# A projection whose high and low weight halves go through TensorE in one 512-column product

**Trace summary.** The page is one execution under the profiler, slowest core; times in us unless marked ns, Lnnn a source line. Parts: engine busy times, 40 slices in busy tenths (PEclk is TensorE's granted clock), DMA queues, the critical chain, the costliest instruction groups (busy, mean ns, idle before and its releaser), DMA issues.

```text
span 1040.5 us, 27298 instructions
## 1 busy us (share of the span) xinstructions
PE 992.5 (95%) x11204; PEld 855.0 (82%) x11204; DVE 663.9 (64%) x982; ACT 462.3 (44%) x912; POOL 282.6 (27%) x293
## 2 busy tenths in 40 slices
PE   5899999999999999999999998999988999999997
PEld 5898779987778888988889987888776888887786
DVE  5648365644665547765557722787778877787387
ACT  5522213221222222332212323776788877887353
POOL 2300000000000001111011110441286666666497
PEclk9999999999999999999999999999999999999999
DMA  6367698697988788779778786866544242521443
GB/s 233 113 243 268 199 348 341 235 349 299 353 328 312 316 309 326 281 328 373 308 301 306 284 284 188 237 150 146 129 102 99 75 102 63 111 60 52 142 164 141
DMA packets 121473, 234.02 MB, mean 225 GB/s; under 512 B 60552, under 2 KB 91272, under 8 KB 103952
## 3 DMA queue, kind: packets, MB, share of 16 engines
q1 hardware_dynamic: 96016, 209.33, 58.4%
q10 hardware_dynamic: 25344, 23.08, 6.5%
HBM read 204.52 MB, written 27.86 MB: 223 GB/s over the span
## 4 chain that ended last, share of the span: by engine, by line
PE 76%; DVE 7%; POOL 6%; issue 5%; ACT 4%; DMA 1%; ACTq 1%; DVEq 0%; POOLq 0%; SPq 0%
PE bank L881 28%; PE bank L868 8%; PE bank L945 7%; PE bank L988 6%; PE bank L1732 6%; PE bank L1239 5%; PE bank L1215 4%; PE bank L1192 4%; PE bank L973 3%; DVE pr L1476 2%; PE bank L1254 1%; PE bank L1170 1%; DVE om L1487 1%; POOL o_nat L1907 1%; POOL m_stat L1894 1%
## 5 line engine op out<-in xcount | busy, mean ns | idle before, releaser
L881 PE MATMUL bank<-w_hi,hT_hi 128*128 128x256 f32 (+1 forms) x896 | 259.8, 290 | 3.5 <-DVE hT_lo L615 3.1
L881 PE MATMUL bank<-w_hi,hT_lo 128*128 128x256 f32 (+1 forms) x896 | 253.1, 282 | 0.6 <-issue 0.6
L881 PE MATMUL bank<-w_lo,hT_hi 128*128 128x256 f32 (+1 forms) x896 | 253.2, 283 | 0.0
L881 PEld LDWEIGHTS bank<-w_hi,hT_hi 128*128 128x128 f32 x896 | 170.8, 191 | 8.4 <-DVE hT_lo L615 5.1
L881 PEld LDWEIGHTS bank<-w_hi,hT_lo 128*128 128x128 f32 x896 | 170.7, 191 | 0.8 <-issue 0.8
L881 PEld LDWEIGHTS bank<-w_lo,hT_hi 128*128 128x128 f32 x896 | 171.0, 191 | 0.1
L531 ACT ACTIVATE u_out<-bank 128x256 f32<-128x256 f32 x112 | 42.9, 383 | 260.2 <-PE bank L881 259.7
L725 DVE STREAM_TRANSPOSE k_buf<-k_buf 128x2048 f32<-128x2048 f32 x64 | 145.6, 2294 | 3.5 <-DMA k_buf<-in_cache_sb_k 3.3
L1597 POOL TENSOR_TENSOR pr<-pr,om 128x1023 f32<-128x1023 f32 (+3 forms) x64 | 94.5, 1485 | 65.5 <-DVE om L1487 49.2
L1215 PE MATMUL bank<-ident,pr 128*128 128x128 f32 x576 | 86.1, 277 | 5.2 <-POOL pr L1597 2.7
L1239 PE MATMUL bank<-pT,v_nat 128*64 128x128 f32 x1152 | 85.6, 280 | 0.0
(11 more groups left out here) (217 smaller groups left out, 1947.9 us busy)
## 6 DMA issues: line engine op xcount, KB each, us to landing
k_buf<-in_cache_fox_k SPq DMA_DIRECT2D x32, 1024.0 KB, 9.3
v_ring<-in_cache_fox_v SPq DMA_DIRECT2D x32, 1024.0 KB, 8.8
k_buf<-in_cache_sb_k SPq DMA_DIRECT2D x32, 1024.0 KB, 10.1
v_ring<-in_cache_sb_v SPq DMA_DIRECT2D x32, 1024.0 KB, 8.7
w_raw<-in_w_in SPq DMA_DIRECT2D x14, 1024.0 KB, 8.4
out<-u_out ACTq DMA_DIRECT2D x72, 128.0 KB, 5.3
q_scratch<-u_out ACTq DMA_DIRECT2D x64, 128.0 KB, 5.8
k_nat<-out SPq DMA_DIRECT2D x32, 256.0 KB, 4.1
```

The lines of the kernel that those rows point to most:

```text
L881: mm = pe.matmul(bank[:, U + i % 2, w_cols(c)], a[:, k, hcols(s)], b[c % 2][:, k, w_cols(c)], start=(k == 0 and n == 0), stop=(k == KD - 1 ...
```

**Old kernel.**

| what | us |
|---|---|
| median of three runs (1043.2 to 1044.78) | 1043.31 |
| the profiled execution, its own time | 1042.21 |
| span of its profile | 1040.5 |
| TensorE busy | 992.5 |
| VectorE busy | 663.9 |
| ScalarE busy | 462.3 |
| GpSimd busy | 282.6 |

**Reference program.**

```python
h = rmsnorm(x, norm_g)
u = jnp.einsum("btd,de->bte", h, w_in)     # 1152 tokens x 1024 -> 4104 columns
# u is split into q, k, v and gate of the forgetting and of the stick-breaking group
# (512 columns each) and 8 forget columns; k and v are outputs too
oa = fox_attend(...)                       # softmax with forget bias, 8 heads of 64
ob = sb_attend(...)                        # stick-breaking: sigmoid times a product scan over the keys, 8 heads
y = rmsnorm(x + concat(rmsnorm(oa) * silu(za), rmsnorm(ob) * silu(zb)) @ w_out, final_norm_g)
```

**Change tried.** For chunks 2 to 15, in the pieces that are not crosswise (94 of the 144), the high part of a tile is multiplied by the high and the low weights in one product of 2 x 256 columns that fills a whole bank; the low part's product with the high weights is added into the first half, as before. The two halves of the bank are then added by a VectorE reduction that writes the piece into the ring, in place of ScalarE's copy. High and low weights become two views of one tile, at the same addresses as before. ScalarE still issues the store of every piece, after the piece is in the ring.

```diff
-        w_hi, w_lo, w_raw = [], [], []
+        w_hi, w_lo, w_raw, w_both = [], [], [], []
         for i in range(2):
             at, wide = AT_W + 8 * KD * NCOL * i, NCOL + H * i
-            w_hi.append(place(at, f"w_hi{i}", [P, KD, wide], F32R))
-            w_lo.append(place(at + 4 * KD * wide, f"w_lo{i}", [P, KD, wide], F32R))
+            w_both.append(place(at, f"w_both{i}", [P, 2, KD, wide], F32R))
+            w_hi.append(w_both[i][:, 0])
+            w_lo.append(w_both[i][:, 1])
...
+        def halved(i):
+
+            return i // T >= 2 and not crosswise(i)
...
-                act.activation(u_out[:, r % UO, :], bank[:, U + i % 2, 0:NCOL], ACT.Copy).then_inc(u_moved, 1)
+                if not halved(i):
+                    act.activation(u_out[:, r % UO, :], bank[:, U + i % 2, 0:NCOL], ACT.Copy).then_inc(u_moved, 1)
                 act.wait_ge(u_moved, i + 1)
                 act.dma_start(piece_rows(i // T, TILES[i % T]), u_out[:, r % UO, :]).then_inc(u_stored[r % UO], 16)
...
             def piece(i):
+                if halved(i):
+                    dve.wait_ge(u_ready, i + 1)
+                    dve.wait_ge(u_moved, i)
+                    ring_free(dve, RING[i])
+                    dve.tensor_reduce(u_out[:, RING[i] % UO, :], bank[:, U + i % 2, :].rearrange("p (a e) -> p e a", a=2),
+                                      AX.X, ALU.add).then_inc(u_moved, 1)
...
+                if halved(i):
+                    out = bank[:, U + i % 2, :]
+                    for k in range(KD):
+                        pe.matmul(out.rearrange("p (a e) -> p a e", a=2), hT_hi[:, k, hcols(s)], w_both[c % 2][:, :, k, 0:NCOL],
+                                  start=(k == 0), stop=(k == KD - 1), skip_group_check=True)
+                        mm = pe.matmul(out[:, 0:NCOL], hT_lo[:, k, hcols(s)], w_hi[c % 2][:, k, 0:NCOL], start=False,
+                                       stop=(k == KD - 1), skip_group_check=True)
+                    mm.then_inc(u_ready, 1)
+                    return
```

**After the run.** Slower: a run takes 2.5% more time than it did.

| kernel | median us | runs | span of the profiled execution |
|---|---|---|---|
| before | 1044.05 | 4 (1043.20 to 1047.48) | 1040.5 |
| with the change | 1070.37 | 4 (1069.73 to 1072.48) | 1068.2 |

The ratio is 1.0247, 95% interval 1.0226 to 1.0268: slower by 26.3 us.

The account below looks back on a forecast made before the run. The prediction took TensorE, streaming one product after another, to bound the kernel where the change acts. Its terms summed as 1043.3 - 13 + 25 + 6 = 1061 us, range 1046 to 1073.

Parts of the forecast that it names:

- 13 us saved by the wide products: TensorE, 94 changed pieces: one wide product for two narrow ones saves 0.018 us, over 8 k about 13 us.
- 25 us lost in the stick-breaking units: Eight stick-breaking units: TensorE loses 3.1 us in each, waiting for a bank and for the probabilities, 25 us in all.
- 6 us lost elsewhere: Forgetting units and splitting of weights, which also hold VectorE: an estimated 6 us added.
- 0.217 us a wide product: Crosswise 512-column products: 23 of them fill 5.00 us, 0.217 us each, against 0.235 us for two narrow ones.
- 3.1 us a unit forecast: Each stick-breaking unit: about 1.8 us lost at the bank and another 1.3 us at the probabilities.
- 1.8 were forecast: Stick-breaking unit: reduction behind VectorE's scan ends near 392.4, TensorE wants the bank at 390.6: about 1.8 us lost.
- 1.3 were forecast: Stick-breaking unit: probabilities ready near 399.2, TensorE comes at 397.9: another 1.3 us lost.
- The 399.2 us: Time the probabilities are ready, after the late reduction, ScalarE's second sigmoid (1.9 us) and GpSimd's product (3.81 us).
- The way named as strongest for a gain: Other work of TensorE covers the late reductions and the 13 us stay: 1031 us; chance of faster 0.10.

**Why the prediction was right, and where its terms were off.**

The forecast was 1061 us, made of 13 us saved by the wide products, 25 us lost in the stick-breaking units and 6 us lost elsewhere; measured were 1070.37 us, in its range of 1046 to 1073. The cause was right; that the total came out this near is in part luck, since errors in its terms offset each other.

**The main cause was the one forecast.** A piece's move went from an engine that was free when the piece was done to one that works through its queue in order and is then inside a long instruction; with two banks for the pieces, TensorE can't go on. Shown by runs: the move to VectorE alone, with the old products, cost 30.7 us (1074.79 against 1044.13). With the wide products but ScalarE's copy (of half the bank, the other half left out) the kernel took 1035.19 us, so in the changed kernel the moves cost 1070.37 - 1035.19 = 35.2 us. Putting back only the 8 pieces that stand behind a scan brought it to 1049.44, which is 20.9 of the 35.2 us. Putting back 21 pieces, those behind scans, behind the forgetting units' score maxima and in the steps of the weight splits, brought it to 1040.48: another 9.0 us. The other 73 moves, though they keep VectorE busy for 0.68 us each, cost 5.3 us at most, and about 2 us of that (21/94 of 8.9) is only the saving that the 21 narrow pieces give up.

**Saved: 13 us forecast, 8.9 us measured.** By the interval of the run with ScalarE's copy (ratio 0.9873 to 0.9925) the saving is between 7.8 and 13.3 us, so the timed runs alone do not exclude 13. The price behind it was misread all the same: 0.217 us a wide product, taken as 23 products in a window of 5 us. The window counts a product that was already under way at its start. Two starts of the crosswise products in the timeline of the kernel before:

```profile
240.06 0.40 PE L868 MATMUL bank<-hT_hi,w_hi 128*128 128x512 f32 x1
...
244.64 0.39 PE L868 MATMUL bank<-hT_lo,w_hi 128*128 128x512 f32 x1
```

They are 20 distances apart: 4.58 / 20 = 0.229 us, so a wide product saves 0.2352 - 0.229 = 0.006 us against two narrow ones (0.1176 us each), and 752 of them 4.7 us. The trace agrees: where two pieces follow one another without other work, a piece takes 2.86 us before and 2.80 with the wide products and ScalarE's copy (half the time from first to last start, medians of 18 such stretches each), 0.05 us less, or some 5 us for 94. The spans of these two profiled executions differ by 6.0 us (1040.5 and 1034.5). What makes up the rest of the 8.9 us was not located; single runs of the kernel before lie between 1042.49 and 1048.27 us.

**Lost at the scans and probabilities: 3.1 us a unit forecast, about 2 us in a unit without a split.** In five of the eight stick-breaking units TensorE waited 1.21 to 1.31 us for the bank where 1.8 were forecast (in another 0.81), and where it waited for the probabilities, 0.66 to 0.76 us where 1.3 were forecast. The ingredients were right (4.46 us scan, 0.68 us reduction, ScalarE's sigmoid behind it); in the first unit TensorE wanted the bank 5.9 us after its first product behind the scores (387.06 to 392.93, where its idle time began) and not 5.5 as forecast, and the reduction was over 7.2 us after that product (394.22) and not 7.3. The 399.2 us at which the forecast has the probabilities ready does not follow from the durations it names: 392.4 (the end of the late reduction) + 1.9 (ScalarE's second sigmoid) + 3.81 (GpSimd's product) is 398.1. In the trace GpSimd's product ended 6.59 us after the reduction (394.22 to 400.81), that is 0.9 us more than sigmoid and product take, for the store's issue, two small operations and the hand-overs; 392.4 + 6.59 is 399.0, so the time was about right and its working was not. From one unit's scores to the next, the changed kernel took 1.3 to 2.5 us longer than the one with the wide products and ScalarE's copy in four of the seven distances, and 9.8, 3.6 and 3.3 us longer in the first, fifth and sixth, where a split came in the way.

**Lost elsewhere: 6 us forecast, and this was the term that was too small.** The weight splits were taken for a small addition, but in two stick-breaking units one stands ahead of a reduction for which TensorE then waits long. (In the sixth unit another one costs a wait of 0.62 us.) In the first unit the split comes one step after the scan's: ScalarE's half stands behind its second sigmoid, which stands behind the late reduction; VectorE waits 4.28 us for it, its own half takes 4.46 us, and TensorE stands idle for 6.26 us. From these scores to the next unit's took 40.3 us, against 30.8 before (384.59 to 415.37, now 386.58 to 426.89). In the fifth unit the split stands between scan and reduction, and TensorE waits 3.37 us. In the forgetting unit whose split falls into the step after the scores, the probabilities came 2.57 us late. The kernel before has the first unit's split in the same place, right behind the scan, and so the forecast could have priced it from its trace; TensorE has no recorded wait there, and the pieces were ScalarE's to move:

```profile
392.78 5.10 DVE L623 TENSOR_TENSOR w_lo<-w_raw,w_hi 128x2048 fp32r<-128x2048 f32 x1 [1.12 <-ACT w_hi L502]
```

By the runs, the 8 moves behind scans cost 20.9 us (the fifth unit's split with them) where the forecast had 25 for the stick-breaking units, and all other moves 14.3 us where it had 6.

**Not forecast: the clock after the longer waits.** After the waits of 6.26, 3.37 and 2.57 us the granted clock was 0.54 (400 to 405 us), 0.70 (535 to 540) and 0.68 (230 to 235). After those of 1.2 to 1.4 us the windows show 1.00. Missing clock times busy time, summed over windows of 5 us up to 680 us, comes to an estimated 6 us, of which none was in the sum: 4.5 us lie behind these three waits, and 1.5 us from 670 us on, behind a wait of 1.74 us at the start of the prompt's attention. The kernel before has this last wait too and shows 1.00 behind it, but the one with ScalarE's copy shows 0.66 (635 to 640), so these 1.5 us can't be laid to the change. Nor did the clock fall behind every wait of such a length: with the move alone, the same forgetting unit waited 2.50 us, and the windows from 225 to 235 us show 1.00.

So the way and the mechanism were right; the gain was put 4 us too high and the loss 4 us too low (35.2 against 31), and both errors point the same way, to 1070 instead of 1061. Within the loss, the scans' term was 4 us too high and the other 8 us too low, and that these offset each other was luck.

The way named as strongest for a gain, that other work covers the late reductions and 1031 us are reached, did not happen: the two banks give less slack than one scan takes.

**What to carry to other kernels.**

Before work is moved to an engine with idle time, look at what that engine is doing in the very steps in which the work falls due: here the 21 of 94 moves that fall due beside scans, score maxima and weight splits made nearly all of the loss, while the other 73 were nearly free, so a change can be kept where its queue is clear. Follow the chain over every engine that waits for the moved item in order, since a late reduction held ScalarE, ScalarE held the weight split, and the split held the next reduction. And read the rate of a pipelined instruction from distances of starts, not from a window's count: one product too many in 23 made 0.018 us out of a saving that the starts give as 0.006, since the saving is a small difference of two numbers.

**What the runs showed of the hardware that was not expected.**

VectorE's split of the weights (a difference of two tiles in SBUF) takes 2.27 us when GpSimd is idle, but much longer beside GpSimd's product. In the changed kernel it took 4.46 us from 398.50, with GpSimd's product running until 400.81; a lone split of the fifth unit shows the plain duration (timeline of VectorE):

```profile
533.96 2.27 DVE L629 TENSOR_TENSOR w_both<-w_raw,w_both 128x2048 fp32r<-128x2048 f32 x1
```

400.81 + 2.27 = 403.08, and it ended at 402.96; with the eight pieces behind scans put back, where GpSimd's product ran from 393.48 to 397.29, the sum gives 399.56 and the split ended at 399.45. So it did its work after GpSimd's product, not beside it. In the six traces 14 splits have the end of such a product in them, two of these in the kernel before, and each ended 0.12 us before that sum. It holds the other way round as well: in the kernel before, a small product of GpSimd that takes 0.21 us elsewhere (391.75 us) took 2.18 beside a split that had begun 0.16 us earlier (VectorE, then GpSimd):

```profile
518.23 2.27 DVE L623 TENSOR_TENSOR w_lo<-w_raw,w_hi 128x2048 fp32r<-128x2048 f32 x1
...
518.39 2.18 POOL L839 TENSOR_TENSOR d_pn<-d_pn,d_om 128x15 f32<-128x15 f32 x1 [28.05 <-DVE d_om L742]
```

The Trainium skill, "SBUF — State Buffer", section "SBUF: two separate sides", says that VectorE and GpSimd share a pair of ports under an exclusive lock, which a VectorE instruction with two SBUF inputs also needs against a GpSimd instruction that reads SBUF, and that whoever comes second is blocked for the whole of the other's instruction. By that rule the ends would be 403.08 and 399.56, and the two traces agree within 0.12 us. It made the longest stall of this change about 2.2 us longer (4.46 - 2.27).

The clock's cost is seen in the distances of products. Three wide products of the changed kernel, behind the wait of 2.57 us:

```profile
230.61 0.78 PE L894 MATMUL bank<-w_both,hT_hi 128*128 128x512 f32 x1
...
231.40 0.63 PE L894 MATMUL bank<-w_both,hT_hi 128*128 128x512 f32 x1
...
232.04 0.63 PE L894 MATMUL bank<-w_both,hT_hi 128*128 128x512 f32 x1
```

A pair took 0.64 us there (231.40 to 232.04) against 0.35 us at full clock, and the window from 230 to 235 us shows a granted clock of 0.68, a mixture of the two levels of 1.2 and 2.4 GHz.
